# Stick-breaking scores: one full query tile per unit, each head's matmul over its own 64 partitions

### What does this kernel compute?

```python
SB_HEADS, HEAD_DIM, SEQ, BLOCK = 8, 64, 2048, 128
def stick_breaking_attention(q, k, v):            # (B, S, H, 64)
    for i in range(S // BLOCK):
        z = jnp.einsum('bqhd,bkhd->bhqk', q[:, t0:t1], k[:, :t1]).astype(jnp.float32) * 64 ** -0.5
        causal = s_pos < t_pos
        log_beta = jax.nn.log_sigmoid(z)
        log_keep = jnp.where(causal, jax.nn.log_sigmoid(-z), 0.0)
        log_keep_after = lax.cumsum(log_keep, axis=3, reverse=True) - log_keep
        weight = jnp.where(causal, jnp.exp(log_beta + log_keep_after), 0.0)
        outs.append(jnp.einsum('bhqk,bkhd->bqhd', weight, v[:, :t1].astype(jnp.float32)))
```

### What was edited?

The queries of a unit are stored once, as one 128x512 tile, by one scaled copy instead of two half copies; the zero fills of the other halves go. Each head's score matmul takes its own 64 partitions of the keys and of the queries, so it uses only the upper or the lower 64 rows of the array. The planner's cost of a matmul whose stationary operand has 64 partitions is halved.

```diff
     def matmul(self, out, lhsT, rhs, start, stop):
-        return self.spend(max(32.0, rhs.free_size() / 2.4 + 3))
+
+        halves = 2 if lhsT.partition_size() == 64 else 1
+        return self.spend(max(32.0, rhs.free_size() / 2.4 + 3) / halves)
...
-    XQ = [A16(X_Q[a], 1024).rearrange("p (e t) -> p e t", e=2) for a in range(2)]
+    XQ = [A16(X_Q[a], 512) for a in range(2)]
...
             if first:
-                e.wait_ge("xqe", 2 * u)
-                e.wait_ge("xqe", 2 * u + 1)
+                e.wait_ge("xqe", u)
                 e.wait_ge("xke", u)
             z = e.open(("xz", i), (0, 2), 2)
             for h in range(2):
-                ins = e.matmul(z[:, h * 512 + lo:(h + 1) * 512], XK[a][:, kb * 128:(kb + 1) * 128], XQ[u % 2][:, h, lo:512], True, False)
+                pr = slice(64 * h, 64 * h + 64)
+                ins = e.matmul(z[:, h * 512 + lo:(h + 1) * 512], XK[a][pr, kb * 128:(kb + 1) * 128], XQ[u % 2][pr, lo:512], True, False)
             ins.then_inc(e.sem("xz"), 1)
...
         if kind == "xqe":
-            u, h = i // 2, i % 2
-            e.wait_ge("xq", u)
-            if u < 2:
-                e.wait_ge("xq0", u)
-            else:
-                e.wait_ge("xz", UP[u - 2][1])
-            pr = slice(h * 64, h * 64 + 64)
-            e.tensor_scalar(XQ[u % 2][pr, h, :], e.tile(("xq", u))[pr, :], 0.125, op0=ALU.mult).then_inc(e.sem("xqe"), 1)
+            e.wait_ge("xq", i)
+            if i >= 2:
+                e.wait_ge("xz", UP[i - 2][1])
+            e.tensor_scalar(XQ[i % 2], e.tile(("xq", i)), 0.125, op0=ALU.mult).then_inc(e.sem("xqe"), 1)
...
-        elif kind == "xq0":
-            e.memset(XQ[i].rearrange("p e t -> p (e t)"), 0.0).then_inc(e.sem("xq0"), 1)
```

More of the change, by code:

```diff
@@ L121 @@
 PART = {}
-for _part, _kinds in (("stick", "xq xk xv xz xt xo xtr xqe xke xve xoe xte xe xl xs xm xc xa xq0"),
+for _part, _kinds in (("stick", "xq xk xv xz xt xo xtr xqe xke xve xoe xte xe xl xs xm xc xa"),
                       ("memory", "kt kq kr kh kg kk kv kke kve yq yqe ys yp yd yo yl yx ym"),
@@ L1846, in put_project @@
         go("pe", "xq", u)
-        go("dve|act", "xqe", 2 * u)
-        go("dve|act", "xqe", 2 * u + 1)
+        go("dve|act", "xqe", u)
         go("pe", "xk", u)
@@ L1855, in put_x @@
     def put_x(s):
-        if s == 0:
-            go("pool", "xq0", 0)
-            go("pool", "xq0", 1)
         go("pool", "xw", 4 * s)
```

### What did one profiled run look like?

The page is one execution under the profiler, slowest core; times in us unless marked ns, Lnnn a source line. Parts: engine busy times, 40 slices in busy tenths (PEclk is TensorE's granted clock), DMA queues, the critical chain, the costliest instruction groups (busy, mean ns, idle before and its releaser), DMA issues.

```text
span 5570.5 us, 93022 instructions; the slowest of 8 cores (5535.5 to 5570.5 us)
## 1 busy us (share of the span) xinstructions
PE 5298.3 (95%) x33992; PEld 2708.8 (49%) x33992; DVE 2724.6 (49%) x4116; ACT 2903.1 (52%) x4244; POOL 557.6 (10%) x1005
## 2 busy tenths in 40 slices
PE   5898989999999989999999998999999999899999
PEld 3455534444555544444445554444445555344444
DVE  4466643443466655443345665543345666443332
ACT  5777742233877763222487775332268786432121
POOL 1011100010001111010001111100000111110000
PEclk8999989999999999999999999999999999999999
DMA  7544367666233446776523445666742343664442
GB/s 149 88 91 85 78 192 223 225 221 185 62 89 108 139 142 222 234 223 219 145 73 82 136 127 177 229 217 204 239 97 82 87 151 108 215 232 157 168 159 102
DMA packets 348338, 858.32 MB, mean 154 GB/s; under 512 B 162688, under 2 KB 183168, under 8 KB 298752
## 3 DMA queue, kind: packets, MB, share of 16 engines
q1 hardware_dynamic: 336384, 779.75, 43.0%
q0 software_dynamic: 11520, 72.62, 8.3%
HBM read 789.61 MB, written 163.58 MB: 171 GB/s over the span
## 4 chain that ended last, share of the span: by engine, by line
PE 87%; DMA 4%; ACT 4%; DVE 2%; issue 2%; POOL 1%; SPq 0%; DVEq 0%; ACTq 0%; POOLq 0%
PE ps L317 86%; ACT arena L325 4%; DVE arena L335 2%; DMA oall<-arena 1%; DMA ftall<-arena 1%; PE ps L321 1%; DMA arena<-x 1%; POOL arena L335 0%; DMA arena<-wallbf 0%; DVE arena L331 0%; DVE arena L345 0%; DVE ps L335 0%; SPq L353 0%; ACT arena L330 0%; DVE arena L341 0%
## 5 line engine op out<-in xcount | busy, mean ns | idle before, releaser
L317 PE MATMUL ps<-arena 128*128 128x512 bf16 (+4 forms) x32648 | 5243.4, 322 | 228.7 <-ACT arena L325 122.2
L317 PEld LDWEIGHTS ps<-arena 128*128 128x128 bf16 x32648 | 2624.3, 101 | 2774.6 <-issue 521.1
L325 ACT ACTIVATE arena<-ps 128x1024 f32<-128x1024 f32 (+6 forms) x2384 | 1723.3, 758 | 1700.7 <-PE ps L317 1589.8
L325 ACT ACTIVATE arena<-arena 128x1024 bf16<-128x1024 f32 (+5 forms) x971 | 868.4, 908 | 216.6 <-PE ps L321 80.2
L335 DVE TENSOR_TENSOR arena<-arena 128x1024 bf16<-128x1024 bf16 (+7 forms) x1145 | 763.4, 671 | 349.7 <-ACT arena L325 273.1
L335 DVE TENSOR_TENSOR arena<-arena,ps 128x512 bf16<-128x512 f32 (+1 forms) x480 | 380.4, 792 | 917.1 <-PE ps L317 916.6
L335 DVE TENSOR_TENSOR arena<-ps,arena 128x512 bf16<-128x512 f32 (+2 forms) x872 | 656.3, 770 | 263.6 <-PE ps L317 113.4
L325 ACT ACTIVATE arena<-ps,arena 128x512 f32<-128x512 f32 x384 | 263.6, 686 | 619.8 <-PE ps L317 505.2
L335 POOL TENSOR_TENSOR arena<-arena 128x1 f32<-128x1 f32 (+3 forms) x511 | 383.3, 751 | 1008.4 <-ACT arena L325 946.2
L345 DVE SCALAR_TENSOR_TENSOR arena<-arena,ps 128x512 f32<-128x512 f32 x384 | 263.6, 687 | 445.3 <-PE ps L317 252.8
L331 DVE CAST arena<-ps 128x256 bf16<-128x256 f32 (+1 forms) x385 | 216.3, 562 | 275.2 <-PE ps L317 262.6
(11 more groups left out here) (14 smaller groups left out, 201.0 us busy)
## 6 DMA issues: line engine op xcount, KB each, us to landing
arena<-wallbf SPq DMA_DIRECT2D x209, 1024.0 KB, 6.0
arena<-wallbf SPq DMA_DIRECT2D x128, 1088.0 KB, 6.5
arena<-x SPq DMA_DIRECT2D x128, 512.0 KB, 6.4
out<-arena SPq DMA_DIRECT2D x128, 512.0 KB, 3.7
arena<-cf SPq DMA_DIRECT2D x192, 256.0 KB, 3.2
arena<-ftall SPq DMA_DIRECT2D x96, 384.0 KB, 3.9
ftall<-arena SPq DMA_DIRECT2D x264, 128.0 KB, 5.7
arena<-out SPq DMA_DIRECT2D x64, 512.0 KB, 4.4
```

The source lines that it names most:

```text
L317: return self.eng.matmul(out, lhsT=lhsT, rhs=rhs, start=start, stop=stop, skip_group_check=True)
L325: return self.attach(self.eng.activation(out=out, in_=in_, func=func, **kw))
```

### What were the times without the change?

| | |
|---|---|
| median of three runs | 5572.27 us |
| the profiled execution's own time | 5572.09 us |
| its span, slowest core | 5570.5 us (8 cores: 5535.5 to 5570.5) |
| mean granted TensorE clock | 0.98 on all cores |
| TensorE matmul busy | 5298.3 us, 95% (33992 instructions) |
| weight loads busy | 2708.8 us, 49% |
| VectorE busy | 2724.6 us, 49% |
| ScalarE busy | 2903.1 us, 52% |
| GpSimd busy | 557.6 us, 10% |
| TensorE's share of the chain that ended last | 87% |

### Did it help?

Run time stayed within half a per cent, up by 0.36%.

The change made the kernel slightly slower: the ratio to the kernel before is 1.0036, with a 95% interval of 1.0020 to 1.0052. On the 5572.27 us of before that is 5592 us. The seven executions behind this ratio took 5579.68 to 5618.69 us; without the slowest of them the ratio of the means would be 1.0028. The profiled execution took 5583.52 us. Ratios and times are of executions in which neither die (cores 0 to 3, cores 4 to 7) took over 1% longer than the other at a lower granted clock, and where spans are averaged over dies, only dies count whose four cores all had a mean clock of 0.974 or more.

A forecast was written before the change was run, and what follows sets the result against it. TensorE was taken to bound the kernel: from 5572 us, a 125 us ceiling less 38 us for layout changes, taken as 85 us net, gave 5487 us, with 5440 to 5590 holding it 8 times in 10.

The forecast's parts named there:

- TensorE bounds the kernel: Where the change acts, late stick-breaking work: TensorE's matmuls busy 491.95 of 500 us; 229.50 of 260 in the first sequence.
- the two matmuls run beside each other: Score matmuls of each of 640 pieces: the second runs beside the first on disjoint rows, hiding 278,528 columns.
- a ceiling of 125 us: Most the score matmuls could save: 544 hidden matmuls of 512 columns at 0.229 us busy time each.
- the changes of layout cost 0.06 us per piece: Between full-height and half-height matmuls: part of the 0.15 us overlap is lost, 38 us in all.
- the predicted gain of 85 us: Whole kernel: net gain taken from the 125 us ceiling less 38 us, with TensorE nearly bound everywhere.
- The bad case of the prediction: At both layout changes of 640 pieces the array empties: 192 us against 125 gained, about 5640 us; slower had chance 0.22.
- copies and fills lie off the path: On VectorE or ScalarE: 64 fewer copies of 0.69 us, 44 us with idle to spare, and two early fills.
- the new order moves some 10 us either way: Whole program: the new planner cost reorders instructions, some 10 us faster or slower.

### Why was the prediction wrong?

**The main cause, in one sentence.** Running the two heads' score matmuls beside each other hides 278,528 columns / 2.4 GHz = 116 us of TensorE's time, but every stretch of 64-row matmuls between full-height ones costs 0.20 us to enter and leave, and 576 stretches make 115 us, so that nothing was gained, and the kernel came out 0.36% slower (ratio 1.0036, interval 1.0020 to 1.0052).

**That TensorE bounds the kernel: right in the main.** Most of its time passed to the end. With both matmuls of a pair on the same 64 rows, so that they could not overlap, the mean core span was 84 us longer than with the overlap and 95 us longer than before, of 116 us that the overlap hides.

**That the two matmuls run beside each other, with a ceiling of 125 us: right in kind, near in size.** The partner starts 0.003 us after the first. The prediction priced a matmul at 0.229 us, busy time over count, which includes waits and time at 1.2 GHz; columns at 2.4 GHz give 0.213 us and 116 us in all. The Trainium skill, TensorE: Matmul & The Clock Gate, The mechanism, puts the distance between the starts of matmuls on different row groups at about 4 ns. The trace agrees, with 3 ns.

**That the changes of layout cost 0.06 us per piece (one unit and key block): wrong, and this is the step that failed.** The prediction supposed that a part of the 0.15 us of overlap between successive matmuls is lost, and took 38 us for it; 0.06 was a guess. Measured are 0.099 us on the way in and 0.106 on the way out, 0.20 us net of the 0.003 us that any two matmuls have between them: 115 us, three times the term. With this one term put right, the predicted gain of 85 us becomes about 125 - 115 = 10, and with the ceiling at its measured 116 us about zero. The bad case of the prediction, 0.30 us per piece and 5640 us, had the right kind of cost, a full price at both changes, and a price half too high. The first weight load in the new layout waits until some 0.1 us after the last columns of the old one, where it otherwise comes 0.214 us before its own matmul, behind one of 512 columns. The Trainium skill, TensorEngine Tiling (Array Packing), Key Properties, says that changing the tiling mode drains TensorE. The trace agrees as far as it goes: the wait of 0.1 us lies ahead of that load, whose matmul starts 4 ns behind it. What the engine does in the wait, the records do not show.

That the number of changes decides is shown by grouping. With the scores of two key blocks computed in one go, and the order of instructions equal in both kernels, the 64-row version had 391 stretches and took 5652.45 us against 5701.11 us of the full-height one, 0.85% less. Ungrouped, with 589 stretches and again the same order, it took 5584.73 us or more where before took 5568.57 to 5586.8, and once 5623.2.

**That copies and fills lie off the path: right as far as it is shown.** 64 copies of 0.69 us went, 44 us of engine time. The kernel without them, on the old planner cost, had core spans of 5562.4 us on average; with them, and the 64-row matmuls alone, 5562.9 and 5566.8 us in two sets of runs.

**That the new order moves some 10 us either way: about right, but not settled.** With the halved planner cost alone, on full-height matmuls, the ratio was 1.0004 (0.9992 to 1.0017), but averaged over dies the cores took 8 us longer (standard error 2). With the 64-row matmuls alone, in the old order, they took 9 us longer (standard error 4). Together that is about the loss, 13 to 18 us by the same measure. With the whole change on the old planner cost they took 4 us longer (standard error 2), so how the loss is split stays open.

Where it shows is known better, though from one profile of each: the terms at full clock fell by 6.6 us in sum, while the time at the lower clock level, 1.2 GHz, rose from 215.7 to 256.1 us, and the intervals begun there lost 20.9 us more. Of these 40 us, 17 lie between 4600 and 4800 us, where on the slowest core the granted clock was 0.90 in place of 0.96, and TensorE was busy 170.9 of 200 us in place of 181.5. The 64-row matmuls alone had 238.3 us at 1.2 GHz, the planner's cost alone 207.3, and the whole change with the old planner cost 200.8, with longer waits at full clock instead, so that its profiled span was the same as the change's. More time at 1.2 GHz is thus where the loss shows in the change, and not shown to be its cause.

### What carries over to other kernels?

Two matmuls on different halves of the rows run side by side, but each stretch of them costs about 0.20 us in this kernel, which is 0.20 x 2400 = 480 columns: a stretch must hide more than that. By this figure one pair of 512 columns just breaks even, a pair of 384 or fewer loses, and two or more pairs of 512 in a row gain. So count the changes of layout in TensorE's order first, and group before you split the rows. The busy share does not show the price (490.5 of 500 us after, 492.0 before), since the matmul ahead still counts as in flight; look at the distance between starts, or at the idle time before the weight loads.

### What was not expected of the hardware?

- The way out costs as much as the way in: 0.099 and 0.106 us. With both matmuls on the same rows the way out was 0.095 us.
- Two successive 64-row matmuls of 512 columns on the same rows start 0.226 us apart, where full-height ones start 0.216 us apart: 10 ns more each.
- Where the layout stays, the weight load of the next matmul comes 214 ns ahead of its own matmul at full height and 215 ns on the same 64 rows. Where it changes, the load comes 4 ns ahead.
- A weight load for 64 rows lasts 93 ns, hardly less than the 101 ns for 128 rows, but the two loads of a pair overlap (1280 loads busy for 57.0 us).
